# A hybrid decoder block on eight cores: another order of weight panels, and weight splits on VectorE

## The edit

- PANELS: kva comes ahead of rqg; gate2 and br0 come ahead of vb. The stream and TensorE's order follow.
- The weight ring has 13 slots. It begins at 384 bytes instead of 16512, as the scratch that GpSimd's own DMAs would use is cut to 256 bytes. MORE_SLOTS are renamed and tied to other chunks; the wait for `ka_roped` in SyncE's loop is gone, as TensorE itself waits for it before the chunk to which "rope" is tied. `x_own` is issued with the chunks that wait for vb's first chunk. Probabilities and some small tiles have other places and other PSUM banks.
- The rests of the weights (`split_lo`) are computed by VectorE, at places written out in its order, and no longer by GpSimd.
- VectorE no longer squares kb; ScalarE writes the squares as it evicts kb. Norm factors of kb and q are computed together, ahead of the decays' last part.
- The transposes of keys and queries move from gate1 and vb into steps 4 to 6 of vg; those of kaT and the decayed operands stand after two steps of gate1, the scores after four, and the past state behind them. The linear output, the window's probabilities and values stand around gate2, the block's probabilities inside vb.
- Past state and attention values are computed with the two heads of a pair alternating, instead of one head's terms after another's.
- First transfers: x in four pieces (1, 2, 2 and 3 of the eight 128-row groups), the first with the gain, the positions and a count; the key bias is computed on GpSimd from that count instead of loaded; the small inputs are one transfer; ScalarE issues no DMA and loads its table by a dummy copy first. Ten warm-up matmuls instead of eight, and the sum of squares enters kb at step 5 instead of 4.

```diff
@@ -57,9 +57,9 @@
 KGA_W = GK + RANK
 PANELS = [("kga", K, KGA_W, 4, 2), ("kb", K, 512, 4, 2), ("q", K, 1024, 0, 2), ("gate0", K, 1024, 0, 2),
-          ("rqg", K, 768, 0, 2), ("kva", K, 2 * P, 2, 8), ("vg", K, 512, 4, 4), ("gate1", K, 1024, 0, 2),
-          ("vb", K, 512, 4, 4), ("gate2", K, 1024, 0, 2),
-          ("br2", 4, 1024, 0, 2), ("br0", 4, 1024, 0, 2), ("br1", 4, 1024, 0, 2),
+          ("kva", K, 2 * P, 2, 8), ("rqg", K, 768, 0, 2), ("vg", K, 512, 4, 4), ("gate1", K, 1024, 0, 2),
+          ("gate2", K, 1024, 0, 2), ("br0", 4, 1024, 0, 2), ("vb", K, 512, 4, 4),
+          ("br2", 4, 1024, 0, 2), ("br1", 4, 1024, 0, 2),
           ("out", K, 1024, 0, 2)]
...
-SLOTS = 11
-MORE_SLOTS = [("rope", ("vg", 0)), ("block_keys", ("vb", 0)), ("first_rests", ("vb", 0)), ("first_rows", ("vb", 0)),
-              ("last_rests", ("vb", K - 1)), ("linear_values", ("vb", K - 1)), ("decays", ("vb", K - 1)),
-              ("keys_T", ("gate2", 0)), ("probabilities", ("br2", 2))]
+SLOTS = 13
+SCRATCH = 256
+MORE_SLOTS = [("rope", ("gate1", 2)), ("keys_T", ("gate1", 4)), ("linear_values", ("gate2", 4)), ("decays", ("gate2", 4)),
+              ("first_rests", ("vb", 0)), ("first_rows", ("vb", 0)), ("last_rests", ("vb", K - 1)),
+              ("last_rows", ("vb", K - 1)), ("probabilities", ("br2", 2))]
...
-XT_AFTER = {0: (1, 2), 1: (3, 4), 2: (5, 6), 3: (7,)}
-WARM_UP = 8
+HEAD = 16
+X_PIECES = [(0, 1), (1, 3), (3, 5), (5, 8)]
+X_PIECE = {k: n for n, (a, b) in enumerate(X_PIECES) for k in range(a, b)}
+WARM_UP = 10
...
-        R_RING = 16512
+        R_RING = 384
+        assert nc.sbuf_base <= R_RING, nc.sbuf_base
...
+        BANK = {"q": 0, "gate0": 1, "gate1": 0, "rqg": 4, "gate2": 0, "br0": 4, "br2": 3, "br1": 7, "out": 3,
                 "fg0": 4, "fu0": 5, "fg1": 6, "fu1": 7, "fg2": 0, "fu2": 1, "down": 4}
-        KV_BANK = {"kga": (0, 1, 2, 3), "kb": (4, 5, 6, 7), "kva": (0, 0), "vg": (4, 5, 6, 7), "vb": (1, 4, 5, 0)}
-        PM_BANK = (6, 2, 7, 3)
-        PW_BANK = (4, 5)
+        KV_BANK = {"kga": (0, 1, 2, 3), "kb": (4, 5, 6, 7), "kva": (0, 0), "vg": (6, 7, 1, 5), "vb": (6, 7, 1, 5)}
+        PM_BANK = (6, 7, 1, 5)
+        PMT_BANK = (3, 0, 2, 4)
+        PW_BANK = (2, 3)
...
-            def load_xT(k):
-                sp_.dma_start(xT[:, k, :], x_T[:, k, :]).then_inc(xT_landed[k], 16)
+            def load_xT(n):
+                k0, k1 = X_PIECES[n]
+                if n == 0:
+                    sp_.dma_start(x_all[:, 0:HEAD + S], x_head).then_inc(xT_landed[n], 16)
+                else:
+                    src = bass.AP(x_T.tensor, (k0 - 1) * P * S, [[(k1 - k0) * S, P], [1, (k1 - k0) * S]])
+                    sp_.dma_start(xT[:, k0:k1, :].rearrange("p k s -> p (k s)"), src).then_inc(xT_landed[n], 16)
             load_xT(0)
             for i, (first, cols) in enumerate(CHUNKS):
@@ -370,19 +387,15 @@
                 if dep != AT_ONCE:
                     sp_.wait_ge(pe_steps, CHUNK_STEP[dep])
-                if s == MORE_SLOT["rope"] and use == 1:
-                    sp_.wait_ge(ka_roped, 1)
-                if dep == AT["br2", 2][0] and PLACE[i - 1][2] != dep:
+                if dep == AT["vb", 0][0] and PLACE[i - 1][2] != dep:
                     sp_.dma_start(x_ab[:, :], x_own).then_inc(own_landed, 16)
                 src = bass.AP(weights.tensor, first, [[cols, P], [1, cols]])
                 sp_.dma_start(ring[s][:, 0:cols], src).then_inc(w_landed[s], 16)
-                for k in XT_AFTER.get(i, ()):
-                    load_xT(k)
-                if i == 5:
-                    sp_.dma_start(sm[:, :], small_in).then_inc(small_landed, 16)
-                    sp_.dma_start(wal[:, :], w_alpha).then_inc(small_landed, 16)
+                if i + 1 < len(X_PIECES):
+                    load_xT(i + 1)
+                if i == 4:
+                    sp_.dma_start(smalls[:, :], small_in).then_inc(small_landed, 16)
...
-            def split(n):
-                name, k, w = KV_STEPS[n]
-                pool.wait_ge(hi_done, n + 1)
-                raw = slot_of(name, k, 0, w)
-                G.tensor_tensor(lo_of(name, k, w), raw, whi[n % HI_RING][:, 0:w].bitcast(F32),
-                                ALU.subtract).then_inc(lo_done, 1)
-            for n in range(2 * K):
-                split(n)
...
+            link(G.tensor_scalar(kmask[:, :], column[:, :], unseen, NEG, ALU.is_lt, ALU.mult))
...
-            act.dma_start(gcol[:, :], attn_gain).then_inc(gain_landed, 16)
-            act.dma_start(posi[:, :], pos).then_inc(pos_landed, 16)
-            act.dma_start(kmask[:, :], key_bias.to_broadcast([P, S])).then_inc(bias_landed, 16)
...
+                A(kb_sq[:, t, :], PS[:, KV_BANK["kb"][t], :], ACT.Square, scale=rr[:, t:t + 1]).then_inc(kb_out, 1)
+            round_hi(steps("kva")[:4])
...
+            def split_lo(ns):
+                for n in ns:
+                    name, k, w = KV_STEPS[n]
+                    dve.wait_ge(hi_done, n + 1)
+                    V.tensor_tensor(lo_of(name, k, w), slot_of(name, k, 0, w), whi[n % HI_RING][:, 0:w].bitcast(F32),
+                                    ALU.subtract).then_inc(lo_done, 1)
+            def steps(name):
+                return range(KV_AT[name, 0], KV_AT[name, 0] + K)
...
+                split_lo(steps("kga")[k:k + 1])
+            V.tensor_tensor(hO[:, :, :], xT[:, :, PAST:S], gcol.unsqueeze(2).to_broadcast([P, K, OWN]),
                             ALU.mult).then_inc(hO_ready, 1)
+            split_lo(steps("kb")[0:2])
...
+            split_lo(steps("kb")[4:])
...
+            dve.wait_ge(kb_out, T)
+            link(V.reduce_sum(ss[:, 0:T * HEADS].rearrange("p (t h) -> p t h", t=T),
+                              kb_sq[:, :, :].rearrange("p t (h d) -> p t h d", d=HD), AX_X))
+            split_lo(steps("kva")[:4])
...
+            dve.wait_ge(q_out, 1)
+            link(V.tensor_tensor(ropa[:, 0, :, :], qn, qn, ALU.mult))
+            link(V.reduce_sum(ss[:, SS_Q:SS_Q + HEADS], ropa[:, 0, :, :], AX_X))
+            mean_square(every, 0, SS_Q + HEADS, 1.0 / HD)
+            rsqrt(every, 0, SS_Q + HEADS)
...
+            split_lo(steps("kva")[4:])
...
+            rope_keys(0)
+            split_lo(steps("vg")[:2])
+            rope_keys(1)
+            split_lo(steps("vg")[2:4])
             rope(qn.unsqueeze(1), ropa[:, 0:1, :, :], ropb[:, 0:1, :, :], ctq[:, :].unsqueeze(1),
-                 stq[:, :].unsqueeze(1), 1, HEADS, q_roped)
+                 stq[:, :].unsqueeze(1), 1, HEADS, q_roped, SS_Q)
...
+            split_lo(steps("vg")[4:6])
...
+            split_lo(steps("vg")[6:])
...
+            split_lo(steps("vb")[:4])
...
+            dve.wait_ge(pe_steps, DONE["br0", 0])
+            V.scalar_tensor_tensor(qf[:, :], tg[0], 1.0, PS[:, BANK["br0"], :], ALU.add, ALU.mult).then_inc(br0_read, 1)
+            split_lo(steps("vb")[4:])
...
-                if k != 4:
+                if k != 5:
...
-            pair_panel("gate0", hO, free=lambda: pe.wait_ge(q_out, 1))
-            pair_panel("rqg", hO)
-            kv_panel("kva", (T - 2, T - 1), lambda j: pe.wait_ge(gate_out, 1))
+            pair_panel("gate0", hO)
+            kv_panel("kva", (T - 2, T - 1), lambda j: pe.wait_ge(q_out, 1))
+            pair_panel("rqg", hO, free=lambda: pe.wait_ge(soft_done, 1))
...
+            def beside_linear_values(k):
+                if k == 4:
+                    keys_T((0, 1))
+                if k == 5:
                     keys_T((2, 3))
-                if k == 3:
-                    decayed_T()
-                if k == 4:
-                    past_state()
-                if k == 5:
-                    own_chunk()
                 if k == 6:
-                    linear_out()
-            pair_panel("gate1", hO, free=lambda: pe.wait_ge(kva_out, 2), ks=range(0, 4))
-            queries_T()
-            keys_T((0, 1))
-            pair_panel("gate1", hO, ks=range(4, K))
+                    queries_T()
+            def linear_values_free(j):
+                if j == 2:
+                    pe.wait_ge(gate_out, 1)
+                if j == 3:
+                    pe.wait_ge(qdecay_out, 1)
+            kv_panel("vg", range(T), linear_values_free, beside_linear_values)
...
+            pair_panel("gate1", hO, free=lambda: pe.wait_ge(qT_out, 1), ks=range(0, 2))
+            pe.wait_ge(r_read, 1)
+            pe.wait_ge(ka_roped, 1)
...
+            for i in range(2):
                 for t in range(T):
-                    last = tr(PS[:, PM_BANK[i], t * P:(t + 1) * P], pm[:, i, t * P:(t + 1) * P], ident[:, :])
-                last.then_inc(pm_T, 1)
+                    rows = slice(0, P if t < T - 1 else OWN)
+                    for h in (2 * i, 2 * i + 1):
+                        last = mm(PS[(h % 2) * GDK:(h % 2 + 1) * GDK, 4, i * GDV:(i + 1) * GDV],
+                                  ex[rows, t, h * GDK:(h + 1) * GDK], vg[rows, t, h * GDV:(h + 1) * GDV],
```

(89 more changed lines are left out.)

293 lines of the change are left out of this document (117 added, 176 removed).

## Baseline

| | us |
|---|---|
| median of 2 runs | 270.1 (269.65 to 270.54) |
| the profiled execution | 269.44 |
| its span on the slowest core (3) | 267.9 |
| spans of all cores | 263.8 to 267.9 |
| PE busy | 235.8 (88%) |
| DVE busy | 107.3 (40%) |
| ACT busy | 67.8 (25%) |
| POOL busy | 58.9 (22%) |
| DMA moved | 76.84 MB, mean 287 GB/s |

### Its profile

The page is one execution under the profiler, slowest core; times in us unless marked ns, Lnnn a source line. Parts: engine busy times, 40 slices in busy tenths (PEclk is TensorE's granted clock), DMA queues, the critical chain, the costliest instruction groups (busy, mean ns, idle before and its releaser), DMA issues.

```text
span 267.9 us, 3904 instructions; the slowest of 8 cores (263.8 to 267.9 us)
## 1 busy us (share of the span) xinstructions
PE 235.8 (88%) x1317; PEld 143.4 (54%) x1317; DVE 107.3 (40%) x246; ACT 67.8 (25%) x131; POOL 58.9 (22%) x74
## 2 busy tenths in 40 slices
PE   5499968999979999599999999998599999987654
PEld 5499847843458887158777435865233334422110
DVE  1159795601498997971101574130103121100001
ACT  2169330034567212243300573000001010000000
POOL 4169368300079550432310000000000000000000
PEclk9669997999999999979999999999689999999999
DMA  5999999969999995005999999999999999999981
GB/s 104 184 300 331 334 336 347 334 221 278 313 346 329 346 324 213 0 0 159 291 317 333 334 347 344 325 341 337 332 354 329 343 317 315 339 331 357 330 314 43
DMA packets 13555, 76.84 MB, mean 287 GB/s; under 512 B 1760, under 2 KB 2272, under 8 KB 6112
## 3 DMA queue, kind: packets, MB, share of 16 engines
q1 hardware_dynamic: 13104, 76.33, 86.4%
q10 hardware_dynamic: 432, 0.27, 0.9%
HBM read 76.33 MB, written 0.26 MB: 286 GB/s over the span
## 4 chain that ended last, share of the span: by engine, by line
PE 39%; DMA 22%; DVE 21%; SPq 9%; issue 4%; ACT 3%; DVEq 1%; ACTq 0%
PE PS L969 15%; PE PS L923 13%; DMA ring<-in_weights 13%; SPq L380 7%; DMA x_ab<-in_x_own 7%; DMA xT<-in_x_T 3%; DVE ropb L711 2%; DVE ropa L710 2%; SPq L365 2%; PE PS L1081 2%; DVE ropa L764 1%; PE PS L1046 1%; DVE kb L709 1%; DVE ss L765 1%; PE PS L1189 1%
## 5 line engine op out<-in xcount | busy, mean ns | idle before, releaser
L969 PE MATMUL PS<-ring,hO 128*64 128x512 f32 (+1 forms) x176 | 74.0, 574 | 0.3 <-ACT qf L509 0.3
L970 PE MATMUL PS<-ring,hO 128*64 128x512 f32 (+1 forms) x176 | 74.0, 575 | 0.0
L427 POOL TENSOR_TENSOR ring_lo<-ring,whi 128x512 fp32r<-128x512 f32 (+2 forms) x40 | 51.0, 1296 | 73.2 <-ACT whi L480 73.2
L923 PE MATMUL PS<-whi,hT_h 128*128 128x512 f32 (+2 forms) x144 | 40.9, 382 | 7.5 <-ACT whi L480 5.9
L969 PEld LDWEIGHTS PS<-ring,hO 128*64 128x64 f32 x176 | 23.8, 140 | 42.5 <-issue 40.4
L923 PE MATMUL PS<-whi,hT_l 128*128 128x512 f32 (+2 forms) x144 | 39.5, 372 | 0.0
L923 PE MATMUL PS<-ring_lo,hT_h 128*128 128x512 f32 (+2 forms) x144 | 38.5, 364 | 0.1
L923 PEld LDWEIGHTS PS<-whi,hT_h 128*128 128x128 f32 x144 | 26.4, 202 | 13.4 <-issue 9.9
L923 PEld LDWEIGHTS PS<-whi,hT_l 128*128 128x128 f32 x144 | 27.2, 204 | 4.0
L923 PEld LDWEIGHTS PS<-ring_lo,hT_h 128*128 128x128 f32 x144 | 26.5, 198 | 4.2 <-issue 0.3
L969 PE MATMUL PS<-ring,aT 128*64 128x512 f32 x44 | 20.7, 597 | 7.2 <-DMA ring<-in_weights 7.2
(11 more groups left out here) (263 smaller groups left out, 262.0 us busy)
## 6 DMA issues: line engine op xcount, KB each, us to landing
ring<-in_weights SPq DMA_DIRECT2D x58, 1024.0 KB, 20.4
ring<-in_weights SPq DMA_DIRECT2D x12, 768.0 KB, 25.1
xT<-in_x_T SPq DMA_DIRECT2D x8, 256.0 KB, 8.8
ring<-in_weights SPq DMA_DIRECT2D x4, 512.0 KB, 10.4
ring<-in_weights SPq DMA_DIRECT2D x4, 272.0 KB, 8.1
kmask<-in_key_bias ACTq DMA_DIRECT2D x1, 256.0 KB, 10.9
x_ab<-in_x_own SPq DMA_DIRECT2D x1, 256.0 KB, 17.5
out<-x_ab SPq DMA_DIRECT2D x2, 128.0 KB, 2.1
```

The lines of the kernel that those rows point to most:

```text
L427: G.tensor_tensor(lo_of(name, k, w), raw, whi[n % HI_RING][:, 0:w].bitcast(F32), ALU.subtract).then_inc(lo_done, 1)
L923: return mm(PS[:, KV_BANK[name][j], c0:c0 + w], (hT_l if part == 1 else hT_h)[:, k, rows], weights_, start=k == 0 and part == 0 and not (s ...
L969: mm(PS[0:OWN, BANK[name], 0:a], lhs, slot_of(name, k, 0, a), start=k == 0, stop=k == kt - 1)
L970: mm(PS[OWN:P, BANK[name], 0:a], lhs, slot_of(name, k, a, w), start=k == 0, stop=k == kt - 1).then_inc(pe_steps, 1)
```

## Forecast, written ahead of the run

The prediction took a fixed-size weight stream with a hole in it as the bound: stream end 239.5, plus hole 1, plus tail 5.4, gives a span of 245.9 us, and 248 for the median; range 242 to 258.

## Measured

New time over old: 0.9072, so faster.

The changed kernel takes 0.9072 of the time before (95% interval 0.9031 to 0.9113): 244.8 to 245.7 us, against a median of 270.6 in ten runs of the kernel before beside it. Forecast were 248.0, with a range of 242 to 258.

A forecast was written before the change was run, and what follows sets the result against it.

The forecast's parts named there:

- A stream with a hole, now without one: Weight stream after 20 us: 72.4 MB at 330 GB/s ends at 239.5 us, with the hole shrunk to 1 us (0 to 3).
- The tail: After the last wait for weights: last chunk's matmuls, residual add and store, taken to stay at 5.4 us.
- The first 20 us at price 0: Start of the kernel: regrouped first transfers taken to change nothing, with 195 GB/s as before; 0 us.
- The bound of 8 us: Start of the kernel: the most the regrouped transfers would save, if the first stretch ran at the later 326 GB/s.
- Slots freed in time: TensorE frees chunks 35, 39 and 53 at 102.9, 116.1 and 156 us, against issue deadlines of 103.6, 116.3 and 161.
- TensorE's room of 5 us: End of the kernel: TensorE's last matmul without DMA waits at 237.4 us, leaving 5 us of room behind the stream.
- The past state at 2.3: Past state on TensorE: alternating heads take half of 4.63 us, 2.3 (ends 4.6 and 2.3).
- Splits on VectorE at price 0: 40 subtractions moved from GpSimd give VectorE 23.5 us more work, lying beside TensorE at price 0; decays reached near 87.
- E: Rival: SyncE's in-order issue only moves the hole, 15 to 20 us instead of 19; about 267 us, chance 0.05.
- B: Rival: VectorE's chain is late, so TensorE frees chunks 35 and 39 5 to 12 us late; 251 to 259, chance 0.20.
- C: Rival: the stream runs from 336 GB/s and TensorE is last; 243 us, 240 with a faster start, chance 0.06.
- D: Rival: late splits in vg and vb leave TensorE in short waits at 1.2 GHz; 288 us, chance 0.04.

The follow-up runs named there:

- the first experiment: The kernel before, with slot "rope" tied to vb's first chunk instead of vg's and SyncE's wait for ka_roped gone; ratio 0.9965 to the kernel before.

## Looking back

### Why the forecast held, and where its steps did not

- **A stream with a hole, now without one.** Held: rate 329 to 336 GB/s in every stretch after 20 us, forecast 330. The hole was taken at 1 us and is 0. The Trainium skill (HBM Reference, Specifications) gives about 358 GB/s a core when both of a pair stream; the stretches here stay at 329 to 336, and single slices of 6 us reach 352, so the row was the better guide. The tail, forecast at 5.4, is 5.0 (236.68 to 241.7).
- **The first 20 us at price 0.** This term was mis-sized: 254 instead of 195 GB/s on core 3, 3.6 us and nearly the whole difference between the forecast span of 245.9 and 241.7. Two errors are in it. Core 3's 195 stood low among the cores, and what held the start back was not the shape of the transfers of x, which the bound was drawn from, but three loads on ScalarE's queue, which cost 2.3 us or more (mean spans 244.7 and 242.4). The bound of 8 us held it. That core 3 gained so much more than the chip's 1.8 us is chance.
- **Slots freed in time.** The direction held, the sizes were cautious. vg ended at about 98.3, not 102.9; gate1's sixth step at 111.7, not 116.1; vb at 152.0, not 156. All are some 4 us early, as TensorE itself started earlier: it was busy 15.6 of the first 20 us instead of 12.7, and at a granted clock of 0.91 instead of 0.74. By the prediction's own deadlines of 103.6, 116.3 and 161 the margins are 5.3, 4.6 and 9 us. But the stream was 3.6 us ahead too, which brings the deadlines forward: by this estimate 1.7, 1.0 and 5.4 us are left, and at the first two chunks it is as tight as was feared. Two slots less are enough to lose 2.4 us.
- **TensorE's room of 5 us.** Wrong size: 9.9 by the halved bytes. The 4 us by which TensorE is early are in it.
- **The past state at 2.3.** Measured 2.41, and 4.70 in turn: half, as taken. In proportion to the Trainium skill's 2.38 times for three column tiles (TensorE: Matmul & The Clock Gate, Part 3) it was 2.9; the two tiles here gave 4.70 / 2.41 = 1.95 times. What it is worth in time is nothing, as it lies in TensorE's room.
- **Splits on VectorE at price 0.** Held in the changed kernel, and shown there by putting them back. VectorE reached the decays at 83.4, forecast 87.
- **Where the gain comes from.** Here the prediction's account was too simple. It put the hole down to SyncE's stand at ka_roped; taking only that wait away gave 1 us. That reading was wrong: the row says which wait held the queue at 121 us, and in the old order the next ones, for gate1's sixth step (117.9), vb's fourth (132.4) and its last (149.6), hold it nearly as long. The forecast came out all the same, as its stream was worked out from the new kernel's table of slots and not from that reading. Singly undone in the changed kernel, vb's place in the order costs 4.8 us of mean span, the start 2.7, two slots 2.4, splits and heads nothing: about 10 of 23. Added to the old kernel, the rope and the slots give 1.7 and 5.8, and 15.5 are left. Order and start cover 7.5 of those. The other 8 us are argued, not shown: TensorE's waits in the old order on core 3 (4.4 + 3.3 + 3.0 + 1.6 us with thirteen slots), the products that left vb, VectorE's new order with the splits, and kva's place were not tried on the old kernel. In the old order lateness on TensorE can also free slots late, where the changed kernel's 9.9 us of room hide it, so the parts need not add up.
- **Rivals.** A hole that only moves (E) is what the first experiment shows of the old order; the new order keeps it away. A late chain (B), a faster stream (C) and a lower clock by late splits (D) didn't occur: TensorE on core 3 waits for no split, and its clock is 1.00, the higher level, from 20 us on in the changed kernel's stretches.

### What to carry to other kernels

When a queue issues in order, the longest wait may be only one of several: write down for each later chunk which step frees its slot and when its turn comes, before a gain is put down to one wait. Price a wait by where the next one ends, and an engine's slack by an experiment that takes the other bound away (half the bytes), as waits in the trace showed 8.1 us (the mean of six cores) where 9.9 were free. When transfers bound the whole kernel, count the small loads of the first microseconds too, and split the last chunk so that little work stands behind its landing.
